# A hybrid attention and MLP block on eight cores: forget-attention keys projected one pair ahead

**Trace summary.** One profiled execution on the slowest core, in us unless ns is written; L12 is line 12 of the kernel. 1 busy time (PEld: TensorE's weight loads), 2 busy tenths in 40 slices (PEclk: granted clock), 3 DMA queues, 4 the chain that ended last, 5 costly groups with the idle time before them and its releaser, 6 DMA issues.

```text
span 443.8 us, 5703 instructions; the slowest of 8 cores (434.2 to 443.8 us)
## 1 busy us (share of the span) xinstructions
PE 422.3 (95%) x2253; PEld 337.7 (76%) x2253; DVE 319.5 (72%) x415; ACT 257.0 (58%) x350; POOL 31.0 (7%) x63
## 2 busy tenths in 40 slices
PE   6899999999999999999699999999979999999994
PEld 3557777888888887688587877878757888888994
DVE  0787776476797985289657452658778998889793
ACT  3885466585525641540423543457778898996771
POOL 2000000100100101212210000010200000000000
PEclk9999999999999999999989999999998999999999
DMA  6999984283455585776965211069995899999951
GB/s 164 341 316 323 319 273 142 72 242 138 133 143 175 185 251 158 176 256 176 315 224 157 104 48 49 0 167 301 344 389 178 278 328 338 348 324 313 346 235 49
DMA packets 27815, 97.84 MB, mean 220 GB/s; under 512 B 3482, under 2 KB 3560, under 8 KB 27788
## 3 DMA queue, kind: packets, MB, share of 16 engines
q1 hardware_dynamic: 21596, 76.63, 52.1%
q0 software_dynamic: 5472, 19.53, 14.6%
q10 hardware_dynamic: 720, 1.31, 1.4%
HBM read 96.89 MB, written 0.57 MB: 220 GB/s over the span
## 4 chain that ended last, share of the span: by engine, by line
PE 60%; DVE 13%; DMA 12%; ACT 8%; issue 4%; SPq 1%; POOL 1%; DVEq 0%; ACTq 0%; POOLq 0%
PE ps L498 18%; PE ps L500 18%; PE ps L499 17%; DMA ada_late<-ada_tiles 6%; DMA w_raw<-quarters 4%; DVE w_lo L1303 3%; DVE ada_first L1294 2%; DMA x_in<-x 2%; DVE h_lo L1343 2%; ACT h_hi L957 2%; PE ps L643 2%; ACT sh_less_hi L962 2%; ACT x_in L946 2%; PE ps L628 1%; DVE ada_late L1294 1%
## 5 line engine op out<-in xcount | busy, mean ns | idle before, releaser
L1303 DVE TENSOR_TENSOR w_lo<-w_raw,w_hi 128x1024 fp32r<-128x1024 f32 x120 | 142.7, 1223 | 14.8 <-ACT w_hi L918 13.9
L918 ACT ACTIVATE w_hi<-w_raw 128x1024 fp32r<-128x1024 f32 x120 | 123.2, 1055 | 36.8 <-DMA w_raw<-quarters 36.7
L498 PE MATMUL ps<-w_hi,h_hi 128*128 128x512 f32 x192 | 75.6, 394 | 2.1 <-DVE h_lo L1343 1.9
L500 PE MATMUL ps<-w_hi,h_lo 128*128 128x512 f32 x192 | 74.9, 390 | 0.0
L499 PE MATMUL ps<-w_lo,h_hi 128*128 128x512 f32 x192 | 74.9, 390 | 0.0
L498 PE MATMUL ps<-h_hi,w_hi 128*128 128x512 f32 x128 | 50.5, 394 | 0.0
L500 PE MATMUL ps<-h_hi,w_lo 128*128 128x512 f32 x128 | 49.9, 390 | 0.0
L499 PE MATMUL ps<-h_lo,w_hi 128*128 128x512 f32 x128 | 49.8, 389 | 0.0
L498 PEld LDWEIGHTS ps<-w_hi,h_hi 128*128 128x128 f32 x192 | 36.1, 188 | 11.6 <-issue 3.5
L500 PEld LDWEIGHTS ps<-w_hi,h_lo 128*128 128x128 f32 x192 | 36.0, 188 | 7.7
L499 PEld LDWEIGHTS ps<-w_lo,h_hi 128*128 128x128 f32 x192 | 36.1, 188 | 7.3
(11 more groups left out here) (204 smaller groups left out, 698.2 us busy)
## 6 DMA issues: line engine op xcount, KB each, us to landing
w_raw<-quarters SPq DMA_DIRECT2D x120, 512.0 KB, 10.3
ada_first<-ada_tiles SPq DMA_DIRECT2D x16, 512.0 KB, 15.4
ada_mid<-ada_tiles POOLq DMA_DIRECT2D x16, 512.0 KB, 5.3
ada_late<-ada_tiles POOLq DMA_DIRECT2D x16, 512.0 KB, 8.6
x_in<-x SPq DMA_DIRECT2D x8, 512.0 KB, 10.8
c_row<-c POOLq DMA_DIRECT2D x2, 512.0 KB, 8.5
gate_bias<-b_gate ACTq DMA_DIRECT2D x4, 256.0 KB, 4.8
xo_in<-x_own SPq DMA_DIRECT2D x1, 512.0 KB, 13.5
```

Source lines behind the costliest of these rows:

```text
L498: pe.matmul(dst, a[0], b[0], start=start, stop=False)
L500: return pe.matmul(dst, a[1], b[0], start=False, stop=stop)
L918: A(w_hi[s][:, :], w_raw[s][:, :], ACT.Copy).then_inc(w_hi_made, 1)
L1303: V.tensor_tensor(w_lo[s][:, :], w_raw[s][:, :], w_hi[s][:, :].bitcast(F32), ALU.subtract).then_inc(w_lo_dve, 1)
```

**Starting point.**

- timed runs, us: 453.24 median (452.1 lowest, 491.23 highest, 3 runs)
- profiled execution, us: 445.62
- its span, slowest core (7), us: 443.8
- spans of the eight cores, us: 434.2 to 443.8
- busy: TensorE, VectorE, ScalarE, GpSimd: 95%, 72%, 58%, 7%
- DMA: 97.84 MB, mean 220 GB/s

**Reference program.**

```python
h = modulate(rmsnorm(x, g_mix), sh1, sc1)
q_sb, k_sb, v_sb | q_fx, k_fx, v_fx | forget logits = split(h @ w_in)
o_sb = stick_breaking_attention(q_sb, k_sb, v_sb)            # 8 heads, no softmax
o_fx = forgetting_attention(q_fx, k_fx, v_fx, log_f)         # 8 heads, softmax(q.k/8 + F_t - F_s)
g_sb, g_fx = split(sigmoid(h @ w_gate + b_gate))
x = x + gt1 * ((g_sb * (o_sb @ w_out_sb) + g_fx * (o_fx @ w_out_fox)) @ w_o)
h = modulate(rmsnorm(x, g_mlp), sh2, sc2)
x = x + gt2 * (square(relu(h @ w_ff1 + b_ff1)) @ w_ff2 + b_ff2)
return rmsnorm(x, g_final)
```

**Change tried.** The keys of forget pair 5 are projected before the scores of pair 4, those of 6 and 7 ahead by one pair likewise. The odd pairs' keys (5 and 7) lie in k_odd_hi and k_odd_lo, over space that only the stick-breaking half used. out_sb now stands between the values of 5 and the turned probabilities of 6; gate g3 moves to PSUM bank 0, waits for VectorE's multiplication of out_sb (a_copied) and stands on both sides of the turned probabilities of 7. VectorE takes w_lo 26 and 27 before late step 8, and the lists of ScalarE and VectorE follow TensorE's new order. In the mixing stage, the split of the bias b_ff1 goes behind more weight work, w_lo subtractions go between the merges, and keep_warm issues six more matmuls ahead of the turned h2 pieces. GpSimd waits for all scores before its first row sources.

Left out below: the ScalarE list of the same stages, keys_lo (which writes through k_half), and the end of the VectorE list.

```diff
@@ -176,6 +176,8 @@
     surv = [at("surv_early", R_ATT + 10 * KB, [P, HALF], F32), at("surv_late", R_ATT + 6 * KB, [P, T], F32)]
     wT = at("wT", R_ATT + 12 * KB, [P, 12, P], F32)
     k_t = [at(f"k_{s}", R_K + 4 * n * KB, [P, T], F32R) for n, s in enumerate(("hi", "lo"))]
+
+    k_odd_hi = at("k_odd_hi", R_ATT + 6 * KB, [P, T], F32R)
     gates = at("gates", R_G, [P, 2, D], F32)
     q_nat = [at(f"q_nat{m}", o, [P, D_MIX], F32) for m, o in enumerate((R_O, R_ATT + 16 * KB))]
     q_bd = [at(f"q_{s}", o, [P, PAIRS, 2, P], F32R) for s, o in (("hi", R_Q), ("lo", R_B))]
@@ -225,7 +227,9 @@
     ident = small("ident", [P, P], F32)
     ones = small("ones", [P, P], F32)
     ident_b = small("ident_b", [P, P], BF16)
+    first_masks = spot[0]
     mask = [[small(f"mask{m}_{e}", [P, HALF], BF16) for e in range(2)] for m in range(2)]
+    k_odd_lo = [at("k_odd_lo0", R_ATT + 10 * KB, [P, HALF], F32R), at("k_odd_lo1", first_masks, [P, HALF], F32R)]
     cols = small("cols", [P, PACK], F32)
     mod = small("mod", [P, N_MOD * KT], F32)
     g_sc = [small(f"g_sc{n}", [P, KT], F32) for n in range(2)]
@@ -306,8 +310,15 @@
         TURN_BANKS = (2, 3, 7)
         AV_BANK = 7
         k_bank = lambda p: 2 if p == 0 else 0
+
+        def k_half(p, hf):
+
+            if p in (PAIRS + 1, PAIRS + 3):
+                return k_odd_hi[:, halves[hf]], k_odd_lo[hf][:, :]
+            return k_t[0][:, halves[hf]], k_t[1][:, halves[hf]]
+
         Q_BANKS = (0, 7)
-        G_BANKS = (1, 0, 3, 5)
+        G_BANKS = (1, 0, 3, 0)
         FOX_BANKS = (2, 3)
         V_BANKS = (4, 5, 6, 2)
         F_BANKS = (0, 1)
@@ -467,11 +478,10 @@
             gate1_cols, scale2_cols = mod[:, KT * GT1:KT * GT1 + KT], g_sc[1][:, :]
             shift2_cols, gate2_cols = mod[:, KT * SH2:KT * SH2 + KT], mod[:, KT * GT2:KT * GT2 + KT]
             pool.wait_ge(ada_used, MID_STEPS + LATE_STEPS)
+            pool.wait_ge(scores_done, 4 * PAIRS)
             row_source(0, 0, gate1_cols)
             row_source(0, 1, gate1_cols)
             row_source(1, 0, scale2_cols)
-
-            pool.wait_ge(scores_done, 4 * PAIRS)
             g.memset(b1_raw[:, :], 0.0).then_inc(b1_zeroed, 1)
             pool.wait_ge(b1_zeroed, 1)
             for r in (0, B1_LO):
@@ -572,6 +582,8 @@
                     quarter_ready(i)
                 elif p == 1:
                     pe.wait_ge(gate_copied, 1)
+                if p > PAIRS:
+                    pe.wait_ge(k_copied, 2 * p - 1 + hf)
                 for k in range(k0, k1):
                     mm = three(ps[:, k_bank(p) + hf, :], weights(i, P * k, P), half_tokens(hf, k),
                                k == 0, k == KT - 1)
@@ -614,7 +626,7 @@
                     for b in range(1 + e):
                         if e:
                             pe.wait_ge(k_copied, 2 * p + b + 1)
-                        mm = three(dst(e, b), tuple(q[:, p % PAIRS, e, :] for q in q_bd), tuple(k[:, halves[b]] for k in k_t),
+                        mm = three(dst(e, b), tuple(q[:, p % PAIRS, e, :] for q in q_bd), k_half(p, b),
                                    not (fox or b == e), True)
                     mm.then_inc(scores_done, 1)
 
@@ -730,11 +742,13 @@
 
             pe.wait_ge(q_ready, 4)
             own_dense("g2", G_BANKS[2])
+            keys(PAIRS + 1, 0)
+            keys(PAIRS + 1, 1)
             pe.wait_ge(v_fx_copied, TB)
             scores(PAIRS)
-            for p in range(PAIRS, 2 * PAIRS - 1):
-                keys(p + 1, 0)
-                keys(p + 1, 1)
+            for p in range(PAIRS, 2 * PAIRS - 2):
+                keys(p + 2, 0)
+                keys(p + 2, 1)
                 if p == PAIRS:
                     pe.wait_ge(gate_copied, 3)
                 turn_probs(p)
@@ -768,14 +782,18 @@
 
 
             pe.wait_ge(o_ready, 1)
+            pe.wait_ge(k_copied, 4 * PAIRS)
             for kt in range(PAIRS):
                 for hf in range(2):
                     out_tile("out_sb", kt, hf, kt)
+            turn_probs(6)
+            scores(7)
+            values(6)
+            pe.wait_ge(a_copied, 2)
+            own_dense("g3", G_BANKS[3], 0, 4)
             turn_probs(7)
-            own_dense("g3", G_BANKS[3], 0, 4)
-            pe.wait_ge(wT_copied, 6 * PAIRS)
+            own_dense("g3", G_BANKS[3], 4, KT)
             values(7)
-            own_dense("g3", G_BANKS[3], 4, KT)
             for kt in range(PAIRS):
                 fox_out(kt, 0)
             fox_out(0, 1)
@@ -873,6 +891,7 @@
                             pe.wait_ge(row_copied, 6)
                             spread_row(3, 0, 2)
                             spread_row(3, 1, 3)
+                            keep_warm(6, WARM // 4)
                             turn_piece(h2_nat, 0, h2_made, h2_turned)
                             turn_piece(h2_nat, 1, h2_made, h2_turned)
                         turn_before(k, 3, h2_nat, h2_made, h2_turned)
@@ -1036,8 +1055,10 @@
             def keys_hi(p, hf):
                 act.wait_ge(*((w_used, FIRST[f"k{p}"] + 1) if hf else (k_done, p + 1)))
 
-                act.wait_ge(*((scores_done, 2 * p) if p else (first_used, 2 * KT)))
-                A(k_t[0][:, halves[hf]], ps[:, k_bank(p) + hf, :], ACT.Copy).then_inc(k_hi_made, 1)
+                if p == PAIRS + 1:
+                    act.wait_ge(ada_used, MID_STEPS + LATE_STEPS)
+                act.wait_ge(*((scores_done, 2 * (p - (p > PAIRS))) if p else (first_used, 2 * KT)))
+                A(k_half(p, hf)[0], ps[:, k_bank(p) + hf, :], ACT.Copy).then_inc(k_hi_made, 1)
 
             def sigmoids(p):
                 if p:
@@ -1527,59 +1547,60 @@
                 if n < 2:
                     settle(V.tensor_tensor(f_cum[:, :], f_cum[:, :], f_parts[:, n, :], ALU.subtract))
             late_steps(4, 8)
-            lo_quarters(24, 26)
-            late_steps(8, 13)
-            lo_quarters(26, 29)
-            late_steps(13, LATE_STEPS)
+            lo_quarters(24, 28)
+            late_steps(8, 9)
+            lo_quarters(28, 29)
+            late_steps(9, LATE_STEPS)
             keys_lo(4, 0)
             queries_lo(1)
             lo_quarters(29, 31)
             keys_lo(4, 1)
-            lo_quarters(31, 34)
+            lo_quarters(31, 35)
             copy_gate(2)
+            keys_lo(5, 0)
+            keys_lo(5, 1)
+            lo_quarters(35, 36)
             row_max(4)
             normalize(4)
-            keys_lo(5, 0)
-            lo_quarters(34, 35)
-            keys_lo(5, 1)
+            lo_quarters(36, 37)
+            keys_lo(6, 0)
+            lo_quarters(37, 38)
+            keys_lo(6, 1)
             row_max(5)
             copy_outputs(4)
             normalize(5)
             outputs_lo(1, 0, PAIRS)
-            lo_quarters(35, 36)
-            keys_lo(6, 0)
-            lo_quarters(36, 37)
-            keys_lo(6, 1)
+            lo_quarters(38, 39)
+            keys_lo(7, 0)
+            lo_quarters(39, 40)
             outputs_lo(2, 4, 5)
+            keys_lo(7, 1)
+            lo_quarters(40, 41)
             row_max(6)
             copy_outputs(5)
             normalize(6)
             outputs_lo(3, 5, 6)
-            lo_quarters(37, 38)
...
```

More of the change, by code:

```diff
@@ L1136, in _ @@
             keys_hi(4, 1)
-            hi_quarters(32, 33)
+            hi_quarters(32, 33, 34)
+            keys_hi(5, 0)
+            keys_hi(5, 1)
+            hi_quarters(35)
             exps(4)
             load_gate_bias(3)
[L1140 to L1147, removed]
             hi_quarters(36)
@@ L1151, in _ @@
             keys_hi(6, 1)
[L1152 to L1155, removed]
+            copy_turned(4)
+            exps(5)
+            outputs_hi(0, PAIRS)
             hi_quarters(38)
@@ L1158, in _ @@
             hi_quarters(39)
+            outputs_hi(4, 5)
             keys_hi(7, 1)
+            copy_turned(5)
+            hi_quarters(40)
+            exps(6)
+            outputs_hi(5, 6)
+            hi_quarters(41, 42)
             copy_turned(6)
-            hi_quarters(40)
+            hi_quarters(43)
             exps(7)
             outputs_hi(6, 7)
-            hi_quarters(41)
+            hi_quarters(44)
             A(table_junk[:, :], eps_col[:, :], ACT.Sigmoid)
-            hi_quarters(42, 43, 44)
             copy_turned(7)
@@ L1170, in _ @@
             outputs_hi(7, 8)
-            act.wait_ge(scores_done, 4 * PAIRS)
-            act.wait_ge(b1_loaded, 32)
-            A(b1_split[:, :], b1_raw[:, :], ACT.Copy).then_inc(b1_hi_made, 1)
             hi_quarters(47, 48)
@@ L1197, in _ @@
             turned_hi(m_split, 2, merged_turned, m_hi_made)
+            hi_quarters(52)
             turned_hi(m_split, 3, merged_turned, m_hi_made)
-            hi_quarters(52, 53)
+            hi_quarters(53, 54, 55)
             A(table_junk[:, :], eps_col[:, :], ACT.Sqrt)
             copy_row(3, row_gsc, 3)
-            hi_quarters(54, 55)
+            act.wait_ge(scores_done, 4 * PAIRS)
+            act.wait_ge(b1_loaded, 32)
```

(31 more changed lines are left out.)

**Estimate beforehand.** TensorE, busy 95% of the span, was taken to bound the kernel. 5 us from the query stage and 2 to 3 us from the mixing stage summed to 7.5 us, so 453.24 becomes 445.7 us, range 438 to 453.

**After the run.** New time over old: 1.0043, so close to no change.

The kernel after takes 444.9 us (median of 21 runs, lowest 443.02), the kernel before 444.2 us in as many (lowest 441.14): a ratio of 1.0043, 95% interval 1.0027 to 1.006. It is slower by 0.4%, where 1.7% less was forecast. All three executions behind the 453.24 us that the prediction started from fell in a second, slower state of the chip; the medians here are over all executions, and every ratio in this document leaves that state out. The profiled execution before had taken 445.62 us. That 444.9 us lies near the 445.7 us forecast, and inside the range, is luck: the forecast started 9 us too high.

What follows compares the result with a forecast made beforehand.

Steps and rivals of the forecast that it cites:

- The query stage: 5 us gained: Query stage: two more subtractions ahead of the late steps save 3.8 us of wait plus lowered clock, 5 us.
- the weights were there, and VectorE's order of work held them back: Query stage: TensorE's longest wait, 3.8 us, comes from VectorE's order, with no weight load in between.
- The way named for a slower outcome: Gate bank, scores 7, turns and 2 us stalls with lowered clock give about 461 us; slower by over 2%: 0.06.
- the 3.8 us: Query stage: TensorE's longest single wait for low halves of weights, which the change should take off.
- The lowered clock: 1.4 us: Behind the query-stage wait, at 220 to 230 us: clock falls to a mean of 0.83; about 1.4 us saved.
- 230 to 310 us: nothing gained: 230 to 310 us: TensorE has no gap in either order, so moving keys a pair ahead gains nothing by itself.
- 2 us stalls named for a slower outcome: Stalls with a lowered clock in four places, part of the way to about 461 us; slower by over 2%: 0.06.
- The mixing stage: 2 to 3 us gained: Mixing stage: last keys end about 6 us sooner, freeing eight weight slots for loads; 2 to 3 us of about 5.
- TensorE's idle time of 1.7 and 1.6 us: Mixing stage: TensorE's idle time in two stretches of 10 us, put behind a 13.44 us load.
- The fillers: free: Ahead of the turned h2 pieces: six more filler matmuls, about 1.4 us, stand before a wait that should cover them.

**Why the prediction was wrong.**

**The cause.** The kernel became 0.4% slower because VectorE's new list in the query stage costs more than the rest of the change gains. The list puts the low half of k4's weights (w_lo 28) ahead of late step 9. VectorE takes its list in order, the high half of those weights is not there yet, and VectorE sits idle 4.77 us for it on the slowest core, while the tiles of the three steps behind it land at 206.8, 209.1 and 211.5 us and lie unused until 214.2 us:

```profile
213.03 1.23 DVE L1323 TENSOR_TENSOR w_lo<-w_raw,w_hi 128x1024 fp32r<-128x1024 f32 x1 [4.77 <-ACT w_hi L937]
```

The steps free the four ada_late buffers. On core 3 three of the last four tiles are asked for 2.8 to 5.1 us later than in the profile before, the last two take 12.2 and 13.8 us to land instead of 7.3 and 8.4 us, and the last step starts at 228.3 us instead of 221.5 us (means of the cores). Behind it stand k4's low half, the queries and w_lo 29, the first low half of g2's weights, and TensorE waits for them at gate g2, 5.19 us on the slowest core:

```profile
236.62 0.77 PE L508 MATMUL ps<-w_hi,h1o_hi 128*128 128x512 f32 x1 [5.19 <-DVE w_lo L1323]
```

With the old list put back in the changed kernel it took 0.9936 of the time before; with the new list alone in the old kernel 1.0065; and with only that one subtraction moved behind late step 12, the changed kernel took 0.9921.

**The query stage: 5 us gained (wrong, in size and in sign).** Two steps failed. First, "the weights were there, and VectorE's order of work held them back" was right for q_fx, and the new list did take that wait away. But nothing was worked out for the work that then came sooner. The forecast let k4 and g2 follow without a wait, though in VectorE's list k4's low half, the queries and g2's weights all stand behind the last ada_late tile, and such a load was already on the chain. The way named for a slower outcome was waits with a lowered clock, but in the later stages and not here.

Second, the 3.8 us were the wait of one core in one execution. The other cores of that same profile waited 1.6 us or less, and five of them next to nothing. Even there the next slowest cores had spans of 442.0 and 441.9 us against 443.8, so that 5 us off the slowest alone could not make the kernel 5 us faster. The old kernel with a list that removes this wait and makes no new one took 0.9987 of its time, interval 0.9963 to 1.001: about nothing, where 5 us were summed.

**The lowered clock: 1.4 us (right for the one core).** Before, q_fx took 10.9 us on the core that waited 3.8 us and 5.4 us on the cores that did not, so 1.6 us came on top of the wait. The clock falls behind the new wait as well, and costs more there. Behind the 5.19 us of idle time matmuls of 512 columns start 0.43 us apart until 242 us, instead of 0.23 us: the granted clock is then at the lower of its two levels, 1.2 GHz. From g2 to out_fx that core took 77.3 us, against 74.5 us in the kernels without the wait. The page "TensorE: Matmul & The Clock Gate" of the Trainium skill, in "What's actually happening", says that the low clock is the default state and that activity lifts it. The trace agrees: the clock comes back behind a run of matmuls at the low level.

**230 to 310 us: nothing gained (right).** From the start of g2 to that of out_fx it took 74.7 us before and 74.5 to 74.6 us in the two changed kernels whose g2 did not wait (means of the cores). The new buffers for odd pairs, out_sb as a bridge, g3's bank and its wait for the product cost nothing there, and bring nothing. None of the 2 us stalls named for a slower outcome came: behind g2 no wait of TensorE on the slowest core is longer than 1.43 us.

**The mixing stage: 2 to 3 us gained (about right in size, its reason only in part).** The forecast had the last keys end a round sooner, so that the weights load sooner and TensorE's idle time of 1.7 and 1.6 us in this stage goes. From out_fx to the first MLP weights it took 31.4 us before and 29.7 us after; with the old query list the rest of the change was worth 0.6% in all, about 2.8 us. The slower cores gain most: 31.7 to 33.8 us before on cores 1, 3, 5 and 7, against 29.7 us on every core after. The earlier loads are part of this. Before, ScalarE waited 0.7 to 2.8 us for a weight load on exactly these four cores, longest on core 5, and on no other; after, it waits for none:

```profile
306.02 1.06 ACT L918 ACTIVATE w_hi<-w_raw 128x1024 fp32r<-128x1024 f32 x1 [2.81 <-DMA w_raw<-quarters]
```

But TensorE's idle time in w_o, which the forecast put down to the load, was not the load's. Before, on core 7, it waited 0.93, 0.76, 1.46 and 0.16 us for low halves at the start of w_o's groups, though no high half had waited for a load since 308 us, and the four cores where none had waited at all lost as much, 3.3 or 3.4 us. The order of VectorE's and ScalarE's lists held these back (ahead of the 1.46 us ScalarE's high half came behind a table load and a row copy):

```profile
322.64 0.47 PE L498 MATMUL ps<-w_hi,m_hi 128*128 128x512 f32 x1 [0.93 <-DVE w_lo L1303]
...
331.60 0.39 PE L498 MATMUL ps<-w_hi,m_hi 128*128 128x256 f32 x1 [1.46 <-DVE w_lo L1303]
```

After, with the halves of w_o's weights further forward in both lists, one wait of 0.57 us is left of the four on core 3, and w_o takes 13.8 us instead of 18.1 us (means of the cores). More than half of that is lost again on both sides. A new wait of 1.43 us stands in out_fx, where g3 no longer bridges the way from the last values to their product, and the way from the end of w_o to the MLP takes 6.2 us instead of 4.6 us, on a chain that runs through ScalarE's list from 327 to 341 us:

```profile
317.64 0.47 PE L508 MATMUL ps<-w_hi,o_hi 128*128 128x512 f32 x1 [1.43 <-DVE w_lo L1323]
...
332.75 0.39 PE L508 MATMUL ps<-w_hi,m_hi 128*128 128x256 f32 x1 [0.57 <-DVE w_lo L1323]
```

This is read from the traces; no run takes the loads and the order of the lists apart.

**The fillers: free (right as far as measured).** Without them the stretch they stand in was no shorter, 6.2 us both times, and the time could not be told from that of the changed kernel, 1.0037 against 1.0043 of the time before. The granted clock did fall to 0.50 behind it, and the first MLP product took 50.1 us instead of 48.8 us (means of the cores), which the timed runs do not resolve.

**The sum.** Forecast: 5 + 2.5 = 7.5 us less. Measured by the runs: 2.8 us less from the rest of the change, 4.8 us more from the list, and so about 2 us more (0.43% of 444 us is 1.9 us). Both parts come from the one kernel with the old list put back, each give or take 1.5 us, so that they add up is no check. Measured otherwise, the new list alone cost the old kernel 2.9 us, and with w_lo 28 behind step 12 in both kernels the rest of the change gained 0.9921/0.9987, 2.9 us. The sign of the list is sure, its size is 3 to 5 us. That the forecast 445.7 us came near the measured 444.9 us is luck: it started from 453.24 us, where the kernel before has a median of 444.2 us.

**What to carry to other kernels.**

When an engine works through a fixed list, ask of each entry moved forward not only who waits for it but what it waits for itself: an entry whose input is late holds up everything behind it, and where that work frees the buffers of a ring, the delay reaches the next loads and comes back later and larger. Follow a removed wait to the next entry the consumer needs before counting it as gained. And before a wait is put in a sum, look at it on all cores: one that only a single core shows may be worth nothing. The time to start from needs the same look: three executions gave 453.24 us here, the profiled one 445.62 us, and 21 have a median of 444.2 us.

**What was not expected of the hardware.**

Loads of one size, 512 KB, differed in length by more than the wait that was to be removed. The last four ada_late tiles took 7.1 to 13.8 us to land on core 3 in the kernel after, 6.0 to 11.1 us on the same core with w_lo 28 moved, and 7.3 to 8.4 us in the kernel before, in all three beside the stream of weights. What made the longest so long is not shown. The page "DMA: Bandwidth & Descriptors" of the Trainium skill, in "Issuing engines are not separate DMA queues", says that loads issued by different engines run on the same 16 DMA engines and interleave. The trace fits that: the mean busy share of the 16 was 0.92 at 220 to 230 us in the kernel after, while the 13.81 us load was under way.
